# Two transformer layers on eight cores: piece order and gating around the attention, bound squares from evicted tiles, unit end from PSUM, paired conditioning

### Which function is being tuned?

```python
sh1, sc1, g1, sh2, sc2, g2 = split(silu(cond) @ w_ada[l] + b_ada[l], 6)     # the conditioning
h = rms_norm(x, norm1_g[l]) * (1 + sc1) + sh1
p_pool, p_q, p_k, p_v, p_uv = split(h @ w_in[l])                            # 256, 512, 512, 512, 512
y_a = (multiscale_pool(p_pool) @ w_pool[l]) * pool_scale[l]
q1, q2, k1, k2 = rope(halves of p_q, p_k)                                   # rope for the latent tokens only
p   = softmax(q1 @ k1.T / 8) - lam * softmax(q2 @ k2.T / 8)                 # latent keys: 256 cached + 1024
y_b = rms_norm(p @ v, subln_g[l]) * (1 - lam_init)                          # 4 heads of 128
u, v = split(gelu(p_uv)); v = w_sgu[l] @ layer_norm(v) + b_sgu[l]; y_c = u * v   # in chunks of 128 tokens
x = x + g1 * (concat(y_a, y_b, y_c) @ w_out[l])
h2 = rms_norm(x, norm2_g[l]) * (1 + sc2) + sh2
x = x + g2 * ((silu(gate) * up) @ w_ffn_out[l])                             # gate, up = split(h2 @ w_ffn_in[l])
```

### What was edited?

- W_IN_ORDER puts piece 8 first. The clearing of the padding, the loads of cached values and the ones in the values move on GpSimd's queue from ahead of the first w_in piece to ahead of piece 7 (the fifth); VectorE waits for the padding, not ScalarE, and VN moves so that it overlaps other heads' queries.
- The gating of tile 0 stays ahead of the queries and keys; tiles 1 and 2 come after the fourth group of pieces 3 and 1. The pooling steps are spread anew.
- The squares of the bound are taken tile by tile (512 tokens) from the evicted tile, ahead of the rotation, 13 per pair of heads in place of 8 of 768 or 896 tokens; their sums run two groups behind, and the first pair's bound is finished during the second pair's projections.
- At a unit's end the accumulators are multiplied by their inverse sums straight out of PSUM, and the two branches are added in one operation, in place of copies, one multiply and four multiply-adds.
- The 16 conditioning pieces of layer 0 are taken two at a time, in one bank, with one copy and one turn for two. ROOT_LAG and TURN_LAG go from 6, 9 to 7, 10.

```diff
-    VN = aview(A_QT, 6144, BF16).rearrange("p (c n) -> p c n", c=12)
+    VN = aview(A_QT + 6144, 6144, BF16).rearrange("p (c n) -> p c n", c=12)
+    MROW2 = XB[:, 0:2, :].rearrange("p b n -> p (b n)").bitcast(F32)
-    W_IN_ORDER = (0, 5, 6, 8, 7, 3, 1, 4, 2)
+    W_IN_ORDER = (8, 0, 5, 6, 7, 3, 1, 4, 2)
-    ADA_MM = {4 + 5 * i: 8 + i for i in range(16)}
-    ADA_TURN = {8 + 5 * i: 8 + i for i in range(16)}
+    ADA_MM = dict(zip((4, 12, 24, 36, 48, 60, 70, 80), range(8, 24, 2)))
+    ADA_TURN = dict(zip((7, 18, 30, 42, 54, 66, 76, 86), range(8, 24, 2)))
-    ROOT_LAG, TURN_LAG = 6, 9
+    ROOT_LAG, TURN_LAG = 7, 10
...
 # TensorE, projections
-            for t in range(NT):
-                sgv_gate(l, t)
+            sgv_gate(l, 0)
+            waiting, sums = [], []
             for i in QK_ORDER:
+                batch = (i - 1) % 2
+                if i in (3, 4):
+                    sums.append((l, batch, 0))
...
-                        if i == 4 and n >= 1:
-                            bound_sums(l, 0, n - 1)
-                        if i == 2 and n == 0:
-                            bound_sums(l, 0, 7)
-                        if i == 2 and n == 2:
-                            bound_turn(l, 0, 5)
+                        sums.append((l, batch, (1 if i in (3, 4) else 7) + 3 * half + t))
+                        if len(sums) > 2:
+                            bound_sums(*sums.pop(0))
+                        if i in (3, 1) and n == 3:
+                            sgv_gate(l, 1 if i == 3 else 2)
+                        if i == 4 and n == 4:
+                            bound_turn(l, 0, next_bank())
+                        if i == 2 and n == 3:
+                            bound_spread(l, 0, next_bank())
...
-            for p in range(8):
-                bound_sums(l, 1, p)
+            while sums:
+                bound_sums(*sums.pop(0))
...
 # TensorE, attention
                 if l == 0 and g in ADA_MM:
+                    e.wait_ge(*ring_in[slot_of[("ada", 0, ADA_MM[g] + 1)]].at(("ada", 0, ADA_MM[g] + 1)))
+                    for w in psum.take(("ada", 0, ADA_MM[g]), 7):
+                        e.wait_ge(*w)
+                    ada(0, ADA_MM[g] + 1, 7, PIECE)
                     ada(0, ADA_MM[g], 7)
                 if l == 0 and g in ADA_TURN:
-                    ada_turn(0, ADA_TURN[g], 7)
+                    ada_turn(0, ADA_TURN[g], 7, 2)
...
 # ScalarE, after the eviction of a tile of queries or keys (src is the evicted tile)
+            bound_square(l, (i - 1) % 2, (1 if i in (3, 4) else 7) + 3 * half + t, src)
...
-            for p in range(8):
-                bound_squares(l, 1, p)
...
 # VectorE, unit_out
-            for n in range(3):
-                key = ("o", l, i, n)
-                nc_ = 3 if n < 2 else 2
-                src = PS[:, O_BANK + n, 0:nc_ * 129].rearrange("p (c n) -> p c n", n=129)
-                e.wait_ge(*psum.full(key))
-                e.reciprocal(out=RZ[:, b, 3 * n:3 * n + nc_], in_=src[:, :, 128]).then_inc(*dve_o.up((l, i, "r")))
-                e.tensor_copy(out=OS[:, b, 3 * n:3 * n + nc_, :], in_=src[:, :, 0:128]).then_inc(*psum.empty(key))
...
+            def divide(n):
+                c0, c1 = 3 * n, 3 * n + (3, 3, 2)[n]
+                e.tensor_tensor(out=OS[:, b, c0:c1, :], in0=src[n][:, :, 0:128],
+                                in1=RZ[:, b, c0:c1].unsqueeze(2).to_broadcast([128, c1 - c0, 128]),
+                                op=ALU.mult).then_inc(*psum.empty(("o", l, i, n)))
+            inverse(0)
+            e.wait_ge(*dve_o.at((l, i, 0, "r")))
+            divide(0)
+            inverse(1)
+            inverse(2)
...
-            for blk in range(4):
-                e.scalar_tensor_tensor(out=OS[:, b, blk, :], in0=OS[:, b, 4 + blk, :], scalar=RZ[:, b, 8 + blk:9 + blk],
-                                       in1=OS[:, b, blk, :], op0=ALU.mult, op1=ALU.add).then_inc(*dve_o.up((l, i, "y")))
+            e.tensor_tensor(out=OS[:, b, 0:4, :], in0=OS[:, b, 0:4, :], in1=OS[:, b, 4:8, :],
+                            op=ALU.add).then_inc(*dve_o.up((l, i, "y")))
...
 # GpSimd's queue
-            if key[0] == "in" and key[2] == 0:
+            if key[0] == "in" and key[2] == 7:
```

More of the change, by code:

```diff
@@ L328, in build, with bound_columns @@
     rope_no = {key: n for n, key in enumerate(ROTATED)}
[L330 to L342, removed]
+    BOUND_PARTS = [("k", None, None)] + [(kind, hh, t) for kind in "kq" for hh in range(2) for t in range(NT)]
+    def bound_columns(kind, hh, t):
+        if hh is None:
+            return (0, 2, 20, 22)
+        first = {"k": (40 + 8 * hh, 20 * hh + 4, 20 * hh + 12), "q": (56 + 8 * hh, 72 + 16 * hh, 72 + 16 * hh + 8)}[kind][t]
+        return tuple(first + 2 * b for b in range(4))
     UNITS = []
@@ L364, in pe_program, with ada @@
         state = {"fb": 0, "set": 0, "sq": 0}
-        def ada(l, j, bank):
+        def ada(l, j, bank, col=0):
             key = ("ada", l, j)
@@ L374, in ada, with ada_turn @@
                 slot = STG[:, j % 2, :].bitcast(BF16).rearrange("p (k n) -> p k n", k=8)
-            for w in psum.take(key, bank):
-                e.wait_ge(*w)
+            if l == 1 or j < 8:
+                for w in psum.take(key, bank):
+                    e.wait_ge(*w)
             for k in range(8):
                 r = slice(32 * (k % 4), 32 * (k % 4) + 32)
-                ins = e.matmul(PS[r, bank, 0:PIECE], SCT[:, k, :], slot[:, k, :], start=(k < 4), stop=(k >= 4),
+                ins = e.matmul(PS[r, bank, col:col + PIECE], SCT[:, k, :], slot[:, k, :], start=(k < 4), stop=(k >= 4),
                                tile_position=(0, 32 * (k % 4)))
-            ins.then_inc(*psum.fill(key))
-            piece_end[key] = key
-        def ada_turn(l, j, bank):
+            if col == 0:
+                ins.then_inc(*psum.fill(key))
+                piece_end[key] = key
+            else:
+                ins.then_inc(*pe_piece.up(key))
+        def ada_turn(l, j, bank, n=1):
             key = ("adaT", l, j)
@@ L389, in ada_turn @@
             e.wait_ge(*psum.emptied(("ada", l, j)))
-            for i in range(2):
-                ins = e.matmul(PS[:, bank, 2 * i:2 * i + 2], MROW[:, i * 128:(i + 1) * 128], SEL[:], start=True, stop=True)
+            for i in range(2 * n):
+                ins = e.matmul(PS[:, bank, 2 * i:2 * i + 2], (MROW if n == 1 else MROW2)[:, i * 128:(i + 1) * 128], SEL[:],
+                               start=True, stop=True)
             ins.then_inc(*psum.fill(key))
@@ L498, in bound_sums @@
             e.wait_ge(*act_sq.at(("bn", l, batch, p)))
-            for (b, col) in bound_blocks(kind, hh, part):
-                ins = e.matmul(PS[:, 5, col:col + 2], (SQ0, SQ1)[p % 2][:, b * 128:(b + 1) * 128], HALF2[:], start=True, stop=True)
-            if p == 7:
+            for b, col in enumerate(bound_columns(*BOUND_PARTS[p])):
+                ins = e.matmul(PS[:, 5, col:col + 2], SQB[state["sq"] % 4][:, b * 128:(b + 1) * 128], HALF2[:], start=True, stop=True)
+            state["sq"] += 1
+            if p == 12:
                 ins.then_inc(*psum.fill(key))
@@ L654, in pe_program @@
                         tokmajor_k(l, i - 3, c)
[L655 to L657 removed]
+                if i == 1:
+                    while sums:
+                        bound_sums(*sums.pop(0))
             while waiting:
                 rope(waiting.pop())
[L660 removed]
             for j in range(2):
@@ L682, in pe_program @@
                 pv(l, g)
-                if g == 2:
+                if g == 1:
                     bound_turn(l, 1, 7)
-                if g == 5:
+                if g == 3:
                     bound_spread(l, 1, 7)
                 if l == 0 and g in ADA_MM:
+                    e.wait_ge(*ring_in[slot_of[("ada", 0, ADA_MM[g] + 1)]].at(("ada", 0, ADA_MM[g] + 1)))
+                    for w in psum.take(("ada", 0, ADA_MM[g]), 7):
+                        e.wait_ge(*w)
+                    ada(0, ADA_MM[g] + 1, 7, PIECE)
                     ada(0, ADA_MM[g], 7)
                 if l == 0 and g in ADA_TURN:
-                    ada_turn(0, ADA_TURN[g], 7)
+                    ada_turn(0, ADA_TURN[g], 7, 2)
                 if g - TURN_LAG in UNIT_END:
@@ L832, in sq @@
             n = len(sq_user)
-            if n >= 4:
+            if n >= 4 and sq_user[n - 4][0] == "bn":
+                old = sq_user[n - 4]
+                e.wait_ge(*(pe_nb.at(old[1:]) if old[3] < 12 else psum.full(old[:3])))
+            elif n >= 4:
                 tag0, m0, t0 = sq_user[n - 4]
@@ L875, in ev_qk @@
                 e.activation(out=dst, in_=PS[:, bk, :], func=AF.Copy).then_inc(*psum.empty(key))
+                e.wait_ge(*psum.emptied(key))
+                src = dst
             else:
@@ L880, in ev_qk @@
                 e.activation(out=XB[:, n % 3, :], in_=PS[:, bk, :], func=AF.Copy).then_inc(*act_ln.up(("xb", l, i, half, t)))
+                e.wait_ge(*act_ln.at(("xb", l, i, half, t)))
```

(91 more changed lines are left out.)

6 lines of the change are left out of this document (removed).

### What did one profiled run look like?

One profiled execution on the slowest core, in us unless ns is written; L12 is line 12 of the kernel. 1 busy time (PEld: TensorE's weight loads), 2 busy tenths in 40 slices (PEclk: granted clock), 3 DMA queues, 4 the chain that ended last, 5 costly groups with the idle time before them and its releaser, 6 DMA issues.

```text
span 1543.7 us, 23456 instructions; the slowest of 8 cores (1529.9 to 1543.7 us)
## 1 busy us (share of the span) xinstructions
PE 1338.3 (87%) x7794; PEld 676.5 (44%) x7794; DVE 586.3 (38%) x1169; ACT 569.1 (37%) x828; POOL 89.5 (6%) x179
## 2 busy tenths in 40 slices
PE   1648896889899999999994989678899999999995
PEld 1424453445444444444442544344444444444444
DVE  1134783664562222221112477276563111111125
ACT  1436345767472111110023634677654111110112
POOL 3010000000000101100001000000000000000000
PEclk9958997888999999999996999799999999999998
DMA  9370321334144666643213033000022433323214
GB/s 158 123 116 28 69 54 30 63 63 69 28 69 70 115 110 119 108 83 56 43 25 62 28 75 63 15 2 1 1 33 37 69 55 55 51 42 51 38 24 164
DMA packets 34160, 95.15 MB, mean 62 GB/s; under 512 B 7680, under 2 KB 10880, under 8 KB 34048
## 3 DMA queue, kind: packets, MB, share of 16 engines
q0 software_dynamic: 24784, 74.82, 29.5%
q1 hardware_dynamic: 9264, 18.83, 3.7%
HBM read 157.96 MB, written 10.49 MB: 109 GB/s over the span
## 4 chain that ended last, share of the span: by engine, by line
PE 70%; DVE 11%; ACT 6%; issue 6%; DMA 6%; SPq 1%; DVEq 0%; ACTq 0%; POOL 0%; POOLq 0%
PE PS L747 24%; PE PS L774 8%; PE PS L730 5%; PE PS L707 5%; PE PS L428 4%; PE PS L548 4%; PE PS L787 3%; PE PS L800 3%; DMA STG<-xin 3%; PE PS L532 2%; PE PS L456 2%; ACT ARENA L953 2%; DMA RING<-w_in 2%; PE PS L470 2%; PE PS L401 2%
## 5 line engine op out<-in xcount | busy, mean ns | idle before, releaser
L747 PE MATMUL PS<-HY,RING 128*128 128x512 bf16 x1728 | 378.9, 379 | 1.3 <-DVE ARENA L1339 1.3
L747 PEld LDWEIGHTS PS<-HY,RING 128*128 128x128 bf16 x1728 | 167.1, 98 | 202.8 <-issue 6.9
L963 ACT ACTIVATE XB<-PS 128x512 bf16<-128x512 f32 x132 | 70.7, 596 | 370.9 <-PE PS L747 330.4
L953 ACT ACTIVATE ARENA<-PS,NBA 128x1024 bf16<-128x1024 f32 x176 | 187.3, 1114 | 48.0 <-PE PS L533 46.6
L1339 DVE TENSOR_TENSOR ARENA<-PS,XB 128x512 bf16<-128x512 f32 x132 | 84.4, 684 | 226.3 <-PE PS L747 168.5
L840 ACT ACTIVATE SQ<-X 128x512 bf16<-128x512 f32 x120 | 73.0, 627 | 252.1 <-DVE X L1332 251.8
L1332 DVE SCALAR_TENSOR_TENSOR X<-PS,MOD,X 128x512 f32<-128x512 f32 x96 | 72.0, 750 | 219.8 <-PE PS L787 151.4
L548 PE MATMUL PS<-ARENA 128*128 128x129 bf16 x1408 | 131.2, 239 | 16.5 <-DVE TMPF L1296 15.0
L428 PE MATMUL PS<-HY,RING 128*128 128x512 bf16 x576 | 139.2, 395 | 5.7 <-DVE TMPF L1270 2.5
L774 PE MATMUL PS<-ARENA,RING 128*128 128x512 bf16 x576 | 127.9, 379 | 2.3 <-DVE ARENA L1339 2.3
L548 PEld LDWEIGHTS PS<-ARENA 128*128 128x128 bf16 x1408 | 92.1, 106 | 70.5 <-issue 70.0
(11 more groups left out here) (145 smaller groups left out, 1363.0 us busy)
## 6 DMA issues: line engine op xcount, KB each, us to landing
RING<-w_ffn_in POOLq DMA_DIRECT2D x44, 512.0 KB, 5.5
RING<-w_ada POOLq DMA_DIRECT2D x24, 512.0 KB, 5.6
STG<-w_ada POOLq DMA_DIRECT2D x24, 512.0 KB, 6.1
RING<-w_in POOLq DMA_DIRECT2D x18, 512.0 KB, 8.7
RING<-w_ffn_out POOLq DMA_DIRECT2D x16, 512.0 KB, 5.1
STG<-xin SPq DMA_DIRECT2D x12, 512.0 KB, 3.8
yout<-STG SPq DMA_DIRECT2D x12, 512.0 KB, 2.7
RING<-w_out POOLq DMA_DIRECT2D x8, 512.0 KB, 5.3
```

The lines of the kernel that those rows point to most:

```text
L747: ins = e.matmul(PS[:, base + t, :], slot[:, k, jj * 128:jj * 128 + 128], HY[:, k, tile(t)], start=(k == 0), stop=(k == 7))
L953: e.activation(out=EB[:, eb:eb + 2, :], in_=PS[:, sbk:sbk + 2, :], func=AF.Exp, scale=0.125, bias=NBA[:, U["nb"]:U["nb"] + 1]).then_inc(*p ...
```

### How fast was the old version?

| what | value |
|---|---|
| median of 3 runs | 1542.51 us (1541.19 to 1543.02) |
| profiled execution, its own time | 1545.27 us |
| its span (slowest core; others from 1529.9) | 1543.7 us |
| TensorE (PE) busy | 1338.3 us, 87% |
| VectorE (DVE), ScalarE (ACT) busy | 586.3 us, 569.1 us |
| start, layer 0 norm and conditioning, 0 to 112.4 us: PE busy | 45.6 us |
| layer 0, first projections to gating, 112.4 to 185.2 us: PE busy | 60.6 of 72.8 us |
| layer 0, queries and keys, 185.2 to 251.8 us: PE busy | 58.7 of 66.6 us |
| layer 0, before the attention, 251.8 to 263.7 us: PE busy | 5.9 of 11.9 us |
| layer 0, attention, 263.7 to 409.0 us: PE busy | 123.3 of 145.3 us |
| layer 0, output projection and feed-forward, 409 to 810 us: PE busy | 399.4 of 401.0 us |
| layer 0 to layer 1, 810 to 845 us: PE busy | 13.1 of 35.0 us |

### What happened to the run time?

Run time went down by 4.4%.

The changed kernel takes 1474.04 us (median of 5 runs) against 1542.51 us (median of 5): ratio 0.9555, 95% interval 0.9538 to 0.9571, so 66 to 71 us less. The profiled execution's span is 1472.2 us on its slowest core, was 1543.7.

A forecast was written before the change was run, and what follows sets the result against it. The prediction took TensorE, busy for 87% of the span, as the bound and summed cuts in its waits: 14 + 4 + 19 + 7 = 44 us, from 1542.5 to about 1498 us, range 1481 to 1516.

The forecast's parts named there:

- The order of the pieces: Layer starts: piece 8 of w_in loaded first cuts TensorE's wait, 14 us in layer 1 and 4 us in layer 0.
- The projections: Projections of both layers: squares from evicted tiles and gating by tile hide most of TensorE's 14.7 and 8.4 us waits; 19 us.
- The clock: Follow-ups' theory: fewer waits raise TensorE's granted clock, shortening the same matmuls; projection part alone 28 to 31 us; no chance given.
- The attention: Attention of both layers: about 1 us per unit off VectorE's tail, and half as many conditioning turns; 7 us.
- Frees the banks no sooner: Unit ends in attention: dividing straight from PSUM releases accumulator banks no earlier, since a multiply of equal size replaces the copy.
- The way to the other side: VectorE holds back TensorE's banks; later accumulator release costs 1 to 2 us in each of 24 units; 1550 us; slower 0.03.

### Why was the prediction wrong?

The direction was right, the size not: 44 us were forecast, from 1542.5 to 1498 us (1481 to 1516), and 1474 us were measured, 66 to 71 us less. **The main cause of the measured outcome is the reordering of gating and bound squares in the projections: alone it takes 37 us (34 to 40) off, about half of the whole.** The new order of the w_in pieces alone takes 21 us (16 to 26), the paired conditioning together with the longer lags 19 us (15 to 23). These add up to 77 us, 8 more than the whole change gives, and each is known to 3 to 5 us; the remaining piece, the new unit end, was run only together with the lags. Read from the stages of the whole change, the order gave 21 us (forecast 18), the two projection stages 30 (forecast 19), the two attentions 10 (forecast 7), and 6 us lie in the output projections and feed-forward, where the forecast had none and nothing explains them.

**The order of the pieces, forecast 14 + 4 = 18 us: right.** TensorE waited at the start of layer 1 because the piece that it needs first came fourth. With the order alone changed, the stretch from the end of layer 0 to the pooling of layer 1 fell from 73.8 to 57.6 us. In layer 0 the pooling began 2.2 us earlier with the order alone and 4.5 in the whole change (170.5 to 166.0 us).

**The projections, forecast 19 us for both layers: mis-sized by half.** The prediction summed TensorE's waits for the squares and the gating and took a discount, and this is the step that failed: "VectorE gets more work between the rotations there, so I take 19 us for both layers, not all". With this part alone the two stages from the pooling to the first exponential lost 30 us (89.7 to 74.6 and 91.0 to 76.2). TensorE's waits in them fell by 20 us, close to the 19; the other 10 are less busy time for the same matmuls, for which the sum had no term. What shortened is the chain through VectorE and ScalarE. VectorE was not held up by what was moved between its rotations: with two tiles of gating out of the way its first rotation came 6.6 us earlier after the pooling's start, and its last still 5.8 us earlier (73.1 us against 78.9; median of the cores in layer 0, as are the next). The pooling matmuls came 7.4 us earlier, and from them to the first exponential it took 4.1 us in place of 12.0, since the eight squares had gone. So the two gains stand one behind the other on one chain and add up. The rows of before had the waits for it: 14.7 us for the squares, 8.4 for the gating, and these two for the turns and spreads of the bound, 31.5 us in all:

```profile
L512 PE MATMUL PS<-IDF,NB 128*8 128x128 f32 x8 | 1.6, 276 | 5.5 <-DVE NB L1219 5.5
L520 PE MATMUL PS<-IDF,SQ 8*128 8x8 f32 x4 | 0.9, 221 | 2.9 <-DVE SQ L1236 2.9
```

Some 6 us more of the 37 lie in the attentions and in later stages and are not explained.

**The clock was a rival for the missing share, and it falls where it was tried.** TensorE's busy time for the same matmuls fell by 22 us in the whole kernel, and the granted clock in these stages rose: time at 1.2 GHz went from 23 us per layer to 3.4 and 4.7. TensorE had idled in the low stretches: behind 5.7 us of waits around the gating the clock stood at 0.71, and at the spaced sums of the bound at 0.50. Dummy matmuls put into these waits of the kernel before took more than half of that low time away and left the waits. At the sums of the bound the clock rose to 1.00, and the sums still came 0.7 to 0.8 us apart, as before, at the pace of ScalarE's squares; behind layer 1's gating the projection matmuls ran at full clock and the first rotation's matmul came 1.8 us earlier, yet VectorE began that rotation 18.7 us after the pooling's start both times. The stages took 1.1 and 1.3 us more, which is what five dummies ahead of the spread of the bound added, and the whole lost 2 us (5 less to 1 more). There a slow matmul filled time in which TensorE would have waited for VectorE or ScalarE. Not tried are the low time that stayed, 10 us per layer, and the new order at a low clock: whether all of its 30 us would come at a low clock is open. The Trainium skill (TensorE: Matmul & The Clock Gate, Part 1) says that the default state of the engine is throttled and that activity releases it; the rows agree, 0.50 to 1.00 at the sums of the bound. That page of the Trainium skill (Terms) prices a throttled time by the share of the clock that it lacks; here, more than half of that time removed bought nothing in the stages.

**The attention, forecast 7 us: the wrong part was credited.** The prediction put it down to a tail of VectorE that is about 1 us shorter at each unit's end and to half as many conditioning turns, and did not price the lags (the steps from a unit's end to its square root and to its turn) at all. The tail hardly shortened: the sums that the root needs ended 5.2 us after the unit's first reciprocal, was 5.3 (medians over all units; the unit end and the lags changed alone). The unit end with the lags gave 2.5 us (0 to 5), the paired conditioning with the old lags 2 us (0 to 5), the pairs with the new lags 19 us, of which 9.4 and 3.5 us are in the two attentions. Two waits fell between the last two. With the lag of 9 the turns of the units fall on the steps of the paired turns, both in bank 7: the unit's turn waited 3.9 us, with the lag of 10 0.1 us. And ScalarE stood in front of the unit's roots for VectorE's sums, 23.5 us with the lag of 6 and 13.5 with 7, with the next exponentials behind them; TensorE's wait for the exponentials fell from 20.6 to 11.5 us (12.4 in the kernel before, so the pairs had first made it longer). That ScalarE cannot pass a waiting root is what the Trainium skill says of it (TensorE: Matmul & The Clock Gate, Architectural detail: the array is 16× 32×32, not 1× 128×128; its queue is a strict FIFO); the rows agree. Which of the two lags does more was not separated, and the lags were not run without a second change.

**"Frees the banks no sooner": right, and worse than that.** P times V, which multiplies the attention weights by the values, waited 15.0 us for the accumulators before, 15.2 with pairs and lags and the old unit end, and 21.6 to 23.5 with the new one. The second and third bank came free 2.0 and 2.3 us after the unit's first reciprocal, against 1.2 and 1.5 before (medians over all units). So the new unit end may cost some of what the parts' sum is above the whole; its time was not isolated, and that stays open.

**The way to the other side** (VectorE holds the banks back, 1550 us) came true only in the accumulators: released 0.8 us later, they cost 8.5 us of waits over 24 units (23.5 less 15.0), 0.35 us each, where 1 to 2 us were feared.

### What carries over to other kernels?

Follow the chain through all engines, and not TensorE's waits alone: gains that stand one behind the other on a stage's chain add up, and a discount for another engine wants a reason in its own rows. Here VectorE, busy 59.0 of 77.8 us (174.0 to 251.8 us in layer 0), had room. In in-order queues the number of steps between an instruction and its producer is a term of its own: two lags raised by one step each turned paired work that was worth 2 us into 19 us. And before a low clock is blamed, put matmuls into the waits: where they raise the clock and leave the waits, they show whether a faster matmul would only wait.

### What was not expected of the hardware?

Matmuls that do nothing cost next to nothing: 94 of 512 columns, 25.3 us of TensorE's busy time on the slowest core, left the kernel's time where it was (ratio 0.9988, 0.9968 to 1.0008), because most stood in waits; those ahead of the spread of the bound did not, and put the next matmuls 1.3 and 1.4 us later.

The multiply straight out of PSUM took hardly longer than the copy, 510 ns in the mean against 485 (the copies before, then the multiplies after):

```profile
L1296 DVE COPY TMPF<-PS 128x384 f32<-128x384 f32 (+1 forms) x72 | 34.8, 485 | 0.1
...
L1326 DVE TENSOR_TENSOR TMPF<-PS,RZ 128x384 f32<-128x384 f32 (+1 forms) x72 | 34.7, 510 | 5.2 <-DVE RZ L1322 0.3
```

So the banks' later release, 0.8 us for the last two, comes mostly from the order on VectorE: the copies followed one another bank by bank, and the last two multiplies wait for the inverses and their product with lambda.
